# Two transformer blocks on one core: first-table rows of two expert groups requested earlier, and the first norm weight turned by itself

## The edit

Two independent things are done. GpSimd requests the first table's rows of round 1 for groups 0 and 1 (`next_rows_u`) as soon as VectorE has finished a buffer's dot product of round 0, and so still inside the last query job; it takes the numbers straight from `idx`. Round 1 is taken out of the loop and leaves these four requests out (`ahead=2`). At the beginning the first norm weight (`norm_mix`) is also loaded by itself, ahead of the constants, and turned by itself; a one-row ScalarE copy into `rbc` is put ahead of the other small loads, and the turning of all ten tables follows behind the turning of `x`, into another bank, with a copy to `gT` behind the first four splits.

```diff
             # ScalarE
+            act.dma_start(tmp[0:16, P:2 * P], a["norm_mix"].rearrange("(c p) -> c p", p=P)).then_inc(first_gain, 16)
             act.dma_start(cst[:, :], a["cst"]).then_inc(cst_landed, 16)
+            act.wait_ge(mask_row, 1)
+            nc.scalar.activation(rbc[32:33, 0:16], relb[32:33, :], ACT.Copy, scale=0.5)
             for n, name in enumerate(("norm_mix", "norm_mlp", "mix_norm_w", "ffn_norm_w", "ple_norm_w")):
...
             # VectorE
             dve.wait_ge(aux_done, X["gain"] + 1)
-            V_.tensor_copy(gT[:, :], aux(X["gain"])[:, 0:124]).then_inc(aux_evac[X["gain"] % 4], 1)
+            V_.tensor_copy(gT[:, 0:16], aux(X["gain"])[:, 0:16]).then_inc(aux_evac[X["gain"] % 4], 1)
             take_tile("norm0", 0, H_NORM0, 0)
...
             conv(J_QKV, 3)
+            dve.wait_ge(gains_turned, 1)
+            V_.tensor_copy(gT[:, 16:124], banks[2][:, 16:124]).then_inc(gains_taken, 1)
...
             # TensorE
             pe.wait_ge(cst_landed, 16)
-            pe.wait_ge(gain_landed, 16 * 10)
-            nc.tensor.transpose(aux(0)[:, 0:124], tmp[0:124, 0:P], ident[0:124, 0:124]).then_inc(aux_done, 1)
+            pe.wait_ge(first_gain, 16)
+            nc.tensor.transpose(aux(0)[:, 0:16], tmp[0:16, P:2 * P], ident[0:16, 0:16]).then_inc(aux_done, 1)
             for n in range(NT):
                 pe.wait_ge(x_landed[n], 16)
                 turn_tile("norm0", n)
+            pe.wait_ge(gain_landed, 16 * 10)
+            nc.tensor.transpose(banks[2][:, 0:124], tmp[0:124, 0:P], ident[0:124, 0:124]).then_inc(gains_turned, 1)
...
                 cols_job(J_QKV + n, A_QKV + n, before=in_q_job)
+                if g == 0:
+                    pe.wait_ge(gains_taken, 1)
                 cols_job(J_QKV + n + 1, A_QKV + n + 1)
...
             # GpSimd
+            def next_rows_u(g):
+
+                for b in range(EG):
+                    s = GROUPS * EG + g * EG + b
+                    pool.wait_ge(dots_done[g], b + 1)
+                    nc.gpsimd.indirect_dma_start(
+                        out=ubuf[g][b], out_offset=None, in_=a["peer_u"],
+                        in_offset=bass.IndirectOffsetOnAxis(ap=idx[:, s:s + 1], axis=0),
+                    ).then_inc(u_landed[g], 16)
+
...
-            for g in range(2):
-                pool.wait_ge(split_done, 8 * J_GATE + 4 * g + 4)
-                rows_v(g)
+            pool.wait_ge(split_done, 8 * J_GATE + 4)
+            rows_v(0)
+            next_rows_u(0)
+            pool.wait_ge(split_done, 8 * J_GATE + 8)
+            rows_v(1)
+            next_rows_u(1)
             pool.wait_ge(parts_used, used(J_WQ + 3))
...
-            def more_rows(m, i):
+            def more_rows(m, i, ahead=0):
                 for g in range(GROUPS):
                     pool.wait_ge(v_done[g], EG * m * per + EG + i * EG)
                     take_experts(m, i, g)
-                    rows_u(g)
+                    if g >= ahead:
+                        rows_u(g)
                     rows_v(g)
 
-            with pool.Fori(1, per // 4) as i:
+            more_rows(0, 1, ahead=2)
+            with pool.Fori(2, per // 4) as i:
                 more_rows(0, i)
```

More of the change, by code:

```diff
@@ L323, in build @@
         mask_row = sem("mask_row")
+        first_gain = sem("first_gain")
+        gains_turned = sem("gains_turned")
+        gains_taken = sem("gains_taken")
         w_done = sem("w_done")
```

## The program it belongs to

```python
a = rms_norm(x, norm_mix)
qkv = a @ sb_w_qkv                       # 2048 x 6144, the first product of the program
...
def peer_ffn(xn, w_q, sub_keys, u_tab, v_tab):
    qp = (xt @ w_q).reshape(T, 8, 2, 128)                   # the query product
    scores = jnp.einsum('thpd,hpkd->thpk', qp, sub_keys)
    s_top, i_top = lax.top_k(scores, 16)
    ...                                                     # 16 best pairs of each of 8 heads
    idx = jnp.take_along_axis(cand_i, best_pos, axis=-1)    # 128 experts for each token
    g = jax.nn.softmax(best_s, axis=-1)
    h = gelu(jnp.einsum('td,thkd->thk', xc, u_tab[ic]))     # rows of the first table
    return jnp.einsum('thk,thkd->td', gc * h, v_tab[ic])    # rows of the second table
```

## Baseline

| what | value |
|---|---|
| median of 3 runs | 3007.19 us (3006.07 to 3011.74) |
| the profiled execution | 3008.65 us, span 3006.8 us |
| granted TensorE clock, mean | 0.964 |
| busy share: PE, DVE, ACT, POOL | 90%, 56%, 28%, 22% |
| HBM | 835.86 MB read, 279 GB/s over the span |

### One profiled run, no edit

The page is one execution under the profiler, slowest core; times in us unless marked ns, Lnnn a source line. Parts: engine busy times, 40 slices in busy tenths (PEclk is TensorE's granted clock), DMA queues, the critical chain, the costliest instruction groups (busy, mean ns, idle before and its releaser), DMA issues.

```text
span 3006.8 us, 31883 instructions
## 1 busy us (share of the span) xinstructions
PE 2709.5 (90%) x12596; PEld 1932.2 (64%) x12596; DVE 1676.1 (56%) x2518; ACT 846.4 (28%) x1241; POOL 675.0 (22%) x647
## 2 busy tenths in 40 slices
PE   8999999999999999999999787887777887778789
PEld 7999899988999888787798333333333333333347
DVE  4454555544455555545567788755554555555455
ACT  4444544443444444335443000000000100000024
POOL 0000000000000000000003655565454464554510
PEclk9999999999999999999999888999999999999999
DMA  7555555556555556552357999999999999999984
GB/s 246 168 161 163 169 184 184 182 193 195 185 184 186 189 194 206 168 165 78 115 172 282 417 422 421 422 422 422 422 422 415 421 422 422 422 422 422 422 323 143
DMA packets 229983, 839.77 MB, mean 279 GB/s; under 512 B 16215, under 2 KB 23731, under 8 KB 163812
## 3 DMA queue, kind: packets, MB, share of 16 engines
q0 software_dynamic: 73728, 536.90, 43.0%
q1 hardware_dynamic: 155084, 298.44, 30.3%
q10 hardware_dynamic: 1048, 2.70, 0.3%
HBM read 835.86 MB, written 2.13 MB: 279 GB/s over the span
## 4 chain that ended last, share of the span: by engine, by line
PE 63%; DMA 21%; DVE 7%; POOL 4%; issue 4%; ACT 2%; ACTq 0%; POOLq 0%; DVEq 0%
DMA vrows<-in_peer_u,idxc 17%; PE bank L2121 9%; PE bank L1674 8%; PE bank L1677 8%; PE bank L1676 8%; PE bank L1696 7%; PE bank L1700 7%; PE bank L1698 7%; DVE vrows L1532 3%; DMA big<-in_peer_u,idxc 3%; POOL idxc L2237 1%; POOL vrows L2246 1%; PE bank L2056 1%; PE bank L2057 1%; PE bank L2058 1%
## 5 line engine op out<-in xcount | busy, mean ns | idle before, releaser
L943 DVE TENSOR_TENSOR wl<-raw,wh 128x1024 fp32r<-128x1024 f32 x544 | 653.3, 1210 | 684.7 <-ACT wh L531 682.3
L531 ACT CAST wh<-raw 128x1024 fp32r<-128x1024 f32 x544 | 560.3, 1038 | 735.1 <-PE bank L1677 364.0
L1696 PE MATMUL bank<-Ah,wh 128*128 128x256 f32 x1792 | 508.4, 284 | 0.6 <-DVE wl L943 0.6
L1700 PE MATMUL bank<-Ah,wl 128*128 128x256 f32 x1792 | 507.1, 283 | 0.0
L1698 PE MATMUL bank<-Al,wh 128*128 128x256 f32 x1792 | 507.1, 283 | 0.0
L1532 DVE CUSTOM_DVE_ANT_0 big<-big,tmp 128x2048 f32<-128x2048 f32 x128 | 288.4, 2290 | 234.4 <-DMA big<-in_peer_u,idxc 234.4
L1532 DVE CUSTOM_DVE_ANT_0 vrows<-vrows,tmp 128x2048 f32<-128x2048 f32 x128 | 288.3, 2290 | 219.4 <-DMA vrows<-in_peer_u,idxc 217.3
L842 ACT ACTIVATE hgel<-hcur,rstd 128x2 f32<-128x2 f32 x128 | 37.7, 295 | 1188.0 <-DVE hcur L1532 1188.0
L1696 PEld LDWEIGHTS bank<-Ah,wh 128*128 128x128 f32 x1792 | 343.9, 192 | 0.9 <-issue 0.8
L1698 PEld LDWEIGHTS bank<-Al,wh 128*128 128x128 f32 x1792 | 344.0, 192 | 0.1
L1700 PEld LDWEIGHTS bank<-Ah,wl 128*128 128x128 f32 x1792 | 343.9, 192 | 0.0
(11 more groups left out here) (312 smaller groups left out, 3750.1 us busy)
## 6 DMA issues: line engine op xcount, KB each, us to landing
raw<-in_mlp_w SPq DMA_DIRECT2D x128, 1024.0 KB, 5.1
raw<-in_sb_w_qkv SPq DMA_DIRECT2D x48, 1024.0 KB, 5.1
raw<-in_w_in SPq DMA_DIRECT2D x28, 1024.0 KB, 5.1
raw<-in_sb_w_o SPq DMA_DIRECT2D x16, 1024.0 KB, 5.1
raw<-in_w_out SPq DMA_DIRECT2D x16, 1024.0 KB, 5.1
raw<-in_peer_w_q SPq DMA_DIRECT2D x16, 1024.0 KB, 5.2
raw<-in_ple_w_gate SPq DMA_DIRECT2D x16, 1024.0 KB, 5.1
tmp<-line SPq DMA_DIRECT2D x4, 768.0 KB, 6.4
```

The costliest lines, as they stand in the source:

```text
L531: nc.scalar.copy(whv[hq % 4][:, :, 0:width], raw_half[hq][:, :, 0:width]).then_inc(hi_done, 1)
L943: V_.tensor_tensor(wlv[hq % 4][:, :, 0:width], raw_half[hq][:, :, 0:width], whf[hq % 4][:, :, 0:width], ALU.subtract).then_inc(split_done, 1)
L1696: nc.tensor.matmul(o, whv[s][:, c, bs_], xh[:, kc, :], start=kc == 0 and b % 2 == 0, stop=False, skip_group_check=True)
L1700: mm = nc.tensor.matmul(o, wlv[s][:, c, bs_], xh[:, kc, :], start=False, stop=kc == KC - 1, skip_group_check=True)
```

## Measured

The kernel needs nearly the same time, 0.34% less.

| | before | after |
|---|---|---|
| median, 7 runs each | 3009.94 us (3006.07 to 3011.74) | 2998.85 us (2996.86 to 3002.24) |
| profiled execution, span | 3006.8 us | 2995.7 us |
| granted TensorE clock, mean | 0.964 | 0.966 |
| HBM read | 835.86 MB | 835.86 MB |

The ratio of the times is 0.9966, with a 95% interval of 0.9954 to 0.9977: faster by 0.34%, 10.2 us of 3009.94 (6.9 to 13.8). The forecast was 13.3 us.

A forecast was written before the change was run, and what follows sets the result against it. The prediction took the start to be held by TensorE's wait for the small tables and the expert layer to be bound by DMA at 422 GB/s. Savings of 4.8 + 8.5 = 13.3 us gave 2994 us, range 2990 to 3001.

The forecast's parts named there:

- The beginning shifts everything behind it: From the first weight product on, TensorE is busy without a break, so an earlier start should move the whole first half.
- The size of the beginning, 4.8 us: Start of the kernel: first weight product at 15 us instead of 19.84 us, with first weights landing near 12 us.
- The layer is bound by DMA, and rows requested in the job ahead of it shorten it: Expert layer at 422 GB/s; half-share DMA in the last query job leaves about 4.4 MB of room for 4.2 MB.
- The size of the layer, 9.9 us less 1.4 us for holes: Expert layer: four moved requests, 4.2 MB, are worth 9.9 us at 422 GB/s; less 1.4 us, 8.5 us saved.
- allowance of 1.4 us for holes: Expert layer: taken off for the last pair sent only as the job ends and less work behind round 1's first sums.
- The second hole: Round 1 of the expert layer: less work offered behind the first sums; part of the 1.4 us taken off.
- The rival of the forecast, that all is given back: Early requests delay round 0's rows, DMA runs dry, late table turning eats the start: 3009 us; within 0.2% 0.10, slower 0.03.

## Review

### Why the prediction was right in its direction and too large in both sums

The kernel became 10.2 us faster (ratio 0.9966, 0.9954 to 0.9977). The main cause is that idle DMA time just before a DMA-bound layer was filled with rows that the layer needs: in the two traces the layer, from its first request to its last pair's dot product, took 1297.20 us instead of 1302.99, 5.8 us less, and with the early requests alone the program took 3002.95 us beside 3009.33 (ratio 0.9976, 0.9967 to 0.9985). The second cause is the beginning: the first weight product started at 15.92 us instead of 19.84, 3.9 us earlier. With that part alone the ratio was 0.9991 (0.9982 to 1.0), so its share rests on the traces more than on the times.

- **The beginning shifts everything behind it: right.** The forecast had TensorE busy without a break after its first product, so that an earlier start would carry through. The lead was 3.92 us at the first product and 3.78 us at the first expert request, 1590 us later. "Without a break" is not quite so: from 100 to 1590 us of the kernel before TensorE was busy for 1475.6 of 1490 us, but these breaks did not swallow the lead. With the beginning alone 3.75 us of it were left at 1270 us and 1.43 us at the first expert request, as the clock there was 0.90 from 1300 to 1400 us and 0.93 before.
- **The size of the beginning, 4.8 us: too large by 0.9 us.** The forecast put the constants at 7 us and the first weights near 12 us. They came at 7.87 and 13.47 us. The weights held the start: ScalarE waited 0.84 us for them, and 2.45 us of rounding and low half followed. Without the copy that hides the function table the first product came only 0.1 us later (16.11 against 16.01 us), as the 1.28 us of the table load fall into that wait. With the first weights requested earlier, the cast came 1.5 us earlier and the product 0.5 us.
- **The layer is bound by DMA, and rows requested in the job ahead of it shorten it: right.** The layer ran at 422 GB/s before and after, and 2.56 MB more were moved in the same 110 us around its start (40.79 against 38.23 MB), 6.1 us at that rate.
- **The size of the layer, 9.9 us less 1.4 us for holes: too large.** It gave 5.8 us, 6.95 us in the run of the early requests alone. The term that was too small is the allowance of 1.4 us for holes: it had to be 3 to 4 us. There are two holes.
- **The first hole is inside the query job.** The forecast set all the idle room of 20 us against the four requests, named that their buffers come free one dot product after the other, and still took off no more than 1.4 us. The first early request could go only when VectorE's first dot product had freed a buffer, and the second one dot product later: GpSimd waited 5.79 and 3.73 us, and the DMA fell to 86 and 57 GB/s in two slices of 2.75 us. The last two requests went out 3.5 and 2.3 us before the job ended and added nothing inside it: 12.51 MB had been moved by then with two early requests, 12.49 MB with four. They filled only the gap around the job's end (two slices at 372 and 420 GB/s with four early requests, at 274 and 149 with two). From 19 to 44 us of the DMA view, against 422 GB/s, the hole was 13.4 us of DMA time before and 6.4 us after: 7.0 us were filled with requests worth 9.9. So by this estimate 2.9 us of the loss lie here.
- **The second hole is in round 1, and the forecast named it.** The chain of work that ended last in the changed kernel shows what it waits for:

```profile
1629.26 0.98 ACT eacc L818 x2
1630.29 7.13 PE bank L2143 x16
1637.42 20.61 PE bank L2133 x48
1658.09 0.23 POOL idxc L2249
1658.35 0.72 issue
1659.07 3.02 POOL vrows L2258
```

After the last query job TensorE puts `x` into the sums (7.13 us) and adds three groups (20.61 us); only then, at 1658.09 us, may group 2's rows be requested again. TensorE's part of that chain did not get shorter, while the DMA had less left to do, and it lacked 2.4 us of work (1.3 us before). The size of this hole is not fixed: with the early requests alone it was 0.9 us, and the layer took 6.95 us less than before and not 5.8. There GpSimd's first request behind the sums began just before a dot product and took 0.96 us; in the changed kernel it began just behind the start of one and took 3.02 us, as the last line shows. So the second hole cost 1.1 us more than before in one trace and nothing more in the other, and the first hole is the main loss in both. When the dot products were moved two splits ahead, 0.73 MB more were moved inside the job, and the late hole grew to 3.2 us: the layer took 7.28 us less than before, only 0.3 us beyond the early requests alone, where 9 to 10 us would have come if the dot products alone set the gain.

- **The rival of the forecast, that all is given back: wrong.** Part of it is what happened: the DMA did run dry while TensorE caught up, but for 1.1 us more than before, not for the whole gain. The rows of round 0 were not delayed: TensorE's sums began 47.6 us behind the first expert request before and after.
- The forecast 2994 us stood on the first three runs of before (3007.19 us); seven runs gave 3009.94. So 2.75 of the 4.85 us between the forecast and the 2998.85 us measured are the starting point and not the change. Of the 11.1 us between the two profiled executions 1.5 us are put down to the clock.

How much of the first hole each wait costs stays open: in the run with earlier dot products some of GpSimd's requests became slower at the same time. Open too is how much of the second hole is TensorE's sums and how much GpSimd's slower requests. Round 1 was not taken out of GpSimd's loop without the early requests, so what that alone does is not shown.

### What to carry to other kernels

Before counting idle DMA time ahead of a DMA-bound stage as room, ask when the first buffer is free and by whom: only the idle time behind that moment can be filled, and a request that goes out when the queue is already full adds nothing there. Then look at the next chain that does not depend on the DMA, here TensorE's first sums: bytes moved ahead of it can come back as a hole when it is the one that frees the next buffers. Where two changes are independent, the stage times of the traces (first product, first request, last dot product) tell their shares to about a microsecond (equal layers differed by 0.8 us) once the clock's dips of 1.5 to 2.3 us have been found, where the medians alone leave 0.1%, 3 us.

### What the runs showed of the hardware

- **A request that GpSimd begins during a dot product is held until that has ended.** An indirect request, which reads its row numbers from SBUF, took 0.94 us alone. Of the 512 requests of the changed kernel's layer 45 began 0.1 us or more into a dot product of VectorE with two tensors in SBUF (2.28 us): each of them ended 0.80 to 0.85 us behind the end of that dot product and took 1.87 to 3.02 us. It goes by the order: of 93 requests that began before a dot product and ran into it, all but one took 0.93 to 0.96 us. With the dot products moved ahead three requests took 2.74 to 3.04 us. The Trainium skill, page "SBUF — State Buffer", section "Who interferes with whom", says that an instruction of VectorE with two inputs in SBUF contends with a GpSimd instruction that reads SBUF; the trace agrees, with 3.04 against 0.94 us.
- **The granted clock of TensorE differs between executions that do the same work.** After the same stretch, in which TensorE was busy for 2.25 and 2.26 of 4 us, it was 0.57 for 4 us in one execution, mostly the lower of its two levels (1.2 GHz), and 1.00 (2.4 GHz) in another, worth 1.5 us. From 1350 to 1400 us it was 0.90 with the beginning alone and 0.97 with the whole change, and the first expert request came 2.35 us later, of which 0.09 us were there at the first product. The stage behind the last pair's dot product, the same program in all eight traces, took 108.8 to 108.9 us in four of them, 110.4 in one and 112.1 in three; in these three the clock was 0.85 to 0.89 in its first 8 us and 1.00 or 0.98 in the others. The Trainium skill, page "TensorE: Matmul & The Clock Gate", section "What's actually happening", says that the gate's window runs freely, so that the place of a transition depends on where in it the work falls; the trace agrees, with 0.57 and 1.00 at the same place of the program.
